# Three 256-column products into one set of PSUM columns in place of a 512-column and a 256-column product, and another place in SBUF for the operand xs

### What does this kernel compute?

```python
def squared_relu_mlp(h, w_up, w_down):                 # hidden width 8192
    return jnp.square(jax.nn.relu(h @ w_up)) @ w_down

def reference(x, ...):
    for layer in range(DEPTH):                         # DEPTH = 2
        h = rms_norm(x, g[0])
        if layer % 2 == 0:
            mix = even_mixer(h, ...)   # h @ w_in (attention + gated DeltaNet), then @ w_out
        else:
            mix = odd_mixer(h, ...)    # h @ w_in (Griffin recurrent block), then @ w_out
        x = x + rms_norm(mix, g[1])
        h = rms_norm(x, g[2])
        x = x + rms_norm(squared_relu_mlp(h, w_up[layer], w_down[layer]), g[3])
    return x
```

### What was edited?

Wide blocks make the three products of a narrow block, into two banks of their set (`half(s)`). With no right half left, the copy to `lowp` and the addition go; VectorE reads PSUM once, in the scaling (`scaled`) or, in the down stages, in the copy to `y` or the sum with `y`. `xs` moves behind `cols`, `con` and `eps_col`, so that it begins 576 bytes past a multiple of 2048, as `ms`, `hid` and `xbs` do.

```diff
         x = sb("x", [P, KT, T])
+        cols = sb("cols", [P, NCOLS])
+        con = sb("con", [P, NCONST])
+        eps_col = sb("eps_col", [P, 1])[:, 0:1]
         xs = sb("xs", [P, KT, 2, T], F32R)
         lowp = sb("lowp", [P, 2, BT, T])
-        cols = sb("cols", [P, NCOLS])
-        con = sb("con", [P, NCONST])
...
-        eps_col = sb("eps_col", [P, 1])[:, 0:1]
...
+        def half(s):
+
+            return ps[:, 4 * s:4 * s + 2, :].rearrange("p b (j t) -> p (b j) t", j=2)
...
-            def copy_low(q, done, B, s):
-
-                act.wait_ge(S("slots_free"), SLOTS * q + done + SLOTS)
-                ACTIVATE(lowp[:, s], ps[:, 4 * s:4 * s + 4, T:2 * T], ACT.Copy).then_inc(S("low_copied"), 1)
...
-                copy_low(2 * b, PP_IN, b, b % 2)
...
-            def add_parts(out, B, s):
-
-                low = B + 1 if isinstance(B, int) and B < EVEN_ATT else B + 1 - NARROW
-                dve.wait_ge(S("low_copied"), low)
-                V.tensor_tensor(out, ps[:, 4 * s:4 * s + 4, 0:T], lowp[:, s], ALU.add).then_inc(S("sets_free"), 1)
+            def scaled(out, B, s, pairs_done):
+
+                narrow_ready(B, pairs_done)
+                V.tensor_tensor(out, half(s), tokens(r_pre[:, :]), ALU.mult).then_inc(S("sets_free"), 1)
                 dve.wait_ge(S("sets_free"), B + 3)
...
                     dst = y[:, 4 * b:4 * b + 4]
-                    add_parts(dst if part == 0 else ev[:, :, :], B0 + b, s)
+                    narrow_ready(B0 + b, starts[phase][0] + pairs * (b + 1))
+                    if part == 0:
+                        V.tensor_copy(dst, half(s)).then_inc(S("sets_free"), 1)
+                    else:
+                        V.tensor_tensor(dst, dst, half(s), ALU.add).then_inc(S("sets_free"), 1)
+                    dve.wait_ge(S("sets_free"), B0 + b + 3)
                     if part == 1:
-                        V.tensor_tensor(dst, dst, ev[:, :, :], ALU.add).then_inc(S("y_ready"), 1)
-                        dve.wait_ge(S("y_ready"), 4 * SECOND[phase] + b + 1)
+                        dve.sem_inc(S("y_ready"), 1)
...
-                    add_parts(ev[:, :, :], B0 + b, s)
                     if isinstance(b, int) and b == 0 and UPS[phase] % 2 == 0:
                         rstd(name + "_pre", r_pre)
-                    link(V.tensor_tensor(ev[:, :, :], ev[:, :, :], tokens(r_pre[:, :]), ALU.mult))
+                    scaled(ev[:, :, :], B0 + b, s, starts[phase][0] + PP_IN * (b + 1))
...
                     for j in range(BT):
-                        MM(ps[:, 4 * s + j, :], wH[:, slot, kk, j * P:(j + 1) * P], xhl,
-                           start=first and kk == 0, stop=False)
-                        mm = MM(ps[:, 4 * s + j, 0:T], wL[:, slot, kk, j * P:(j + 1) * P], xhl[:, 0, :],
-                                start=False, stop=last and kk == PAIR - 1)
+                        out, w_ = half(s)[:, j], slice(j * P, (j + 1) * P)
+                        MM(out, wH[:, slot, kk, w_], xhl[:, 0, :], start=first and kk == 0 and j % 2 == 0, stop=False)
+                        MM(out, wH[:, slot, kk, w_], xhl[:, 1, :], start=False, stop=False)
+                        mm = MM(out, wL[:, slot, kk, w_], xhl[:, 0, :], start=False,
+                                stop=last and kk == PAIR - 1 and j % 2 == 1)
```

More of the change, by code:

```diff
@@ L649, in out_phase @@
                             extra(p)
-                    copy_low(q, pairs, 0, (s0 + b) % 2)
                     if squares:
@@ L675, in block_ @@
                     splits(q0 + 2 * b, 0, PP_IN - 1, PP_IN)
-                    copy_low(q0 + 2 * b, PP_IN, 0, s)
                     act.wait_ge(S("relu_done"), n0 + b + 1)
@@ L721, in _ @@
                         std("odd_pre", r_pre, 1 - s)
-                    if p == PP_IN - 1:
-                        copy_low(0, p0 + PP_IN * (b + 1), 0, s)
                     splits(0, p0 + PP_IN * b + p, 0, 1)
@@ L763, in _ @@
                 for p in range(10):
-                    if p == 9:
-                        copy_low(0, p0 + 10 * (it + 1), 0, (B0 + 3 * it + 2) % 2)
                     splits(0, p0 + 10 * it + p, 0, 1)
@@ L907, in att_block @@
             def att_block(b):
-                part = att[:, 4 * b:4 * b + 4]
-                add_parts(part, b, b % 2)
                 if b == 0:
@@ L913, in att_block @@
                     link(V.reciprocal(r_col, r_col))
-                last = V.tensor_tensor(part, part, tokens(r_pre[:, :]), ALU.mult)
+                scaled(att[:, 4 * b:4 * b + 4], b, b % 2, PP_IN * (b + 1))
                 if b == EVEN_ATT - 1:
-                    last.then_inc(S("att_done"), 1)
+                    dve.sem_inc(S("att_done"), 1)
             for b in range(EVEN_ATT):
@@ L1208, in two_ @@
                         block_(2 * i + 2 + u, (s0 + u) % 2)
-                fori(dve, chain, UP_BLOCKS // 2 - 1, 2, two_)
+                fori(dve, chain, UP_BLOCKS // 2 - 1, 0, two_)
             def mlp(l, name, following):
@@ L1248, in odd_conv @@
                         dve.wait_ge(S("xb_ready"), b)
-                    add_parts(zpo[:, :, 3:3 + T], Bx0 + b, (Bx0 + b) % 2)
-                    link(V.tensor_tensor(zpo[:, :, 3:3 + T], zpo[:, :, 3:3 + T], tokens(r_pre[:, :]), ALU.mult))
+                    scaled(zpo[:, :, 3:3 + T], Bx0 + b, (Bx0 + b) % 2, px0 + PP_IN * (b + 1))
                 if step < 4:
@@ L1272, in gate_branch @@
             def gate_branch(it):
-                add_parts(ge[:, :, :], Bg0 + it, (Bg0 + 3 * it + 2) % 2)
-                V.tensor_tensor(ge[:, :, :], ge[:, :, :], tokens(r_pre[:, :]), ALU.mult).then_inc(S("ge_ready"), 1)
+                scaled(ge[:, :, :], Bg0 + it, (Bg0 + 3 * it + 2) % 2, pg0 + 10 * (it + 1))
+                dve.sem_inc(S("ge_ready"), 1)
             def gated(it):
```

### What does the profiler show before the change?

One profiled execution on the slowest core, in us unless ns is written; L12 is line 12 of the kernel. 1 busy time (PEld: TensorE's weight loads), 2 busy tenths in 40 slices (PEclk: granted clock), 3 DMA queues, 4 the chain that ended last, 5 costly groups with the idle time before them and its releaser, 6 DMA issues.

```text
span 2395.0 us, 36535 instructions
## 1 busy us (share of the span) xinstructions
PE 2292.5 (96%) x14062; PEld 2036.2 (85%) x14062; DVE 1423.4 (59%) x1485; ACT 1073.7 (45%) x1198; POOL 107.9 (5%) x54
## 2 busy tenths in 40 slices
PE   8998999997999999999998999997999999999996
PEld 6898999996888888888887788886888888888885
DVE  5575556447665444665455887757665444665444
ACT  4354334244444343444444468644444343444442
POOL 1000200202000000000010100011000000000010
PEclk9998999998999999999999999998999999999998
DMA  8732223242555555545544454552555555545552
GB/s 216 246 131 97 97 103 118 99 168 105 185 179 198 186 186 187 185 171 199 187 173 149 142 191 165 187 184 107 191 174 196 184 186 188 186 169 200 186 175 105
DMA packets 109137, 400.13 MB, mean 167 GB/s; under 512 B 12096, under 2 KB 12240, under 8 KB 108912
## 3 DMA queue, kind: packets, MB, share of 16 engines
q1 hardware_dynamic: 107280, 390.30, 46.3%
q0 software_dynamic: 1760, 8.46, 1.8%
HBM read 393.20 MB, written 5.24 MB: 166 GB/s over the span
## 4 chain that ended last, share of the span: by engine, by line
PE 87%; DVE 8%; ACT 2%; DMA 2%; issue 1%; POOL 0%; SPq 0%; ACTq 0%; DVEq 0%; POOLq 0%
PE ps L1339 47%; PE ps L1341 24%; PE ps L1399 3%; PE ps L1400 3%; PE ps L1401 3%; DVE wL L812 2%; DMA raw<-w_stream 2%; DVE x L858 1%; ACT wH L423 1%; PE ps L1557 1%; PE ps L1570 1%; PE ps L1569 1%; PE ps L1381 1%; DVE xs L833 1%; PE ps L1509 0%
## 5 line engine op out<-in xcount | busy, mean ns | idle before, releaser
L812 DVE TENSOR_TENSOR wL<-raw,wH 128x1024 fp32r<-128x1024 f32 x736 | 902.5, 1238 | 841.5 <-ACT wH L423 839.7
L423 ACT ACTIVATE wH<-raw 128x1024 fp32r<-128x1024 f32 x736 | 769.7, 1057 | 1009.5 <-PE ps L1341 742.2
L1339 PE MATMUL ps<-xs,wH 128*128 128x512 f32 x2752 | 988.6, 403 | 44.7 <-DVE xs L833 33.9
L1341 PE MATMUL ps<-xs,wL 128*128 128x256 f32 x2752 | 779.7, 283 | 0.0
L1339 PE MATMUL ps<-hid,wH 128*128 128x512 f32 x2048 | 723.8, 397 | 0.0
L1339 PEld LDWEIGHTS ps<-xs,wH 128*128 128x128 f32 x2752 | 525.3, 191 | 179.9 <-issue 42.5
L1341 PE MATMUL ps<-hid,wL 128*128 128x256 f32 x2048 | 575.5, 281 | 0.0
L1341 PEld LDWEIGHTS ps<-xs,wL 128*128 128x128 f32 x2752 | 528.4, 192 | 0.1
L1339 PEld LDWEIGHTS ps<-hid,wH 128*128 128x128 f32 x2048 | 385.0, 188 | 95.1
L1341 PEld LDWEIGHTS ps<-hid,wL 128*128 128x128 f32 x2048 | 384.4, 188 | 0.0
L1399 PE MATMUL ps<-xs,wH 128*128 128x256 f32 x512 | 151.3, 296 | 0.0
(11 more groups left out here) (290 smaller groups left out, 1796.9 us busy)
## 6 DMA issues: line engine op xcount, KB each, us to landing
raw<-w_stream SPq DMA_DIRECT2D x736, 512.0 KB, 3.3
bias_rows<-arena POOLq DMA_DIRECT2D x1, 3072.0 KB, 36.2
x<-x_t SPq DMA_DIRECT2D x4, 512.0 KB, 11.1
x<-bias_rows POOLq DMA_DIRECT2D x1, 2048.0 KB, 12.3
x<-x_t POOLq DMA_DIRECT2D x1, 2048.0 KB, 8.9
out_t<-x SPq DMA_DIRECT2D x4, 512.0 KB, 2.8
con<-shape_constants POOLq DMA_DIRECT2D x1, 640.0 KB, 8.6
arena<-arena POOLq DMA_DIRECT2D x2, 128.0 KB, 2.6
```

Source lines behind the costliest of these rows:

```text
L423: ACTIVATE(wH[:, s], raw[:, s].rearrange("p (k n) -> p k n", k=PAIR), ACT.Copy).then_inc(S("hi_ready"), 1)
L812: V.tensor_tensor(wL[:, s], raw[:, s].rearrange("p (k n) -> p k n", k=PAIR), wH[:, s].bitcast(F32), ALU.subtract).then_inc(S("lo_ready"), 1)
L1339: MM(ps[:, 4 * s + j, :], wH[:, slot, kk, j * P:(j + 1) * P], xhl, start=first and kk == 0, stop=False)
L1341: mm = MM(ps[:, 4 * s + j, 0:T], wL[:, slot, kk, j * P:(j + 1) * P], xhl[:, 0, :], start=False, stop=last and kk == PAIR - 1)
```

### How fast was the old version?

| | |
|---|---|
| time, median of 3 (lowest to highest) | 2397.29 us (2396.51 to 2397.6) |
| span of the profiled execution | 2395.0 us |
| TensorE busy (products) | 2292.5 us, 96% |
| weight loads busy | 2036.2 us, 85% |
| VectorE busy | 1423.4 us, 59% |
| ScalarE busy | 1073.7 us, 45% |
| granted TensorE clock, mean | 0.980 of full |
| weights read | 736 transfers of 512 KB, 166 GB/s of reading over the span |

### What did the forecast say?

TensorE was taken to bound the up and down blocks, time being steps times pitch. Terms of 61 us (steps), 6 us (existing xs triples) and 6 us (norms) made 73, rounded to 70: 2327 us, 8 in 10 between 2308 and 2372.

### Faster or slower?

The edit saved 0.97% of the run time.

The changed kernel took 2370.6 us, median of 12 runs (2359.79 to 2394.88), against 2397.42 us before (2390.43 to 2401.82, 12 runs): a ratio of 0.9903, 95% interval 0.9879 to 0.9926. That is 27 us less, where 70 had been forecast. The profiled execution took 2386.67 us, with a span of 2384.9 us, so it is one of the longer runs, and it is 10.1 us shorter than the profiled one of before. The run times of the changed kernel spread over 35 us; those of before spread over 11.

The account below looks back on a forecast made before the run.

Parts of the forecast that it names:

- direction and bound: Up and down blocks, 900 to 1100 us: TensorE always busy at full granted clock; faster by over 0.2% at chance 0.89.
- I take the 0.341 us of ms for all, since xs moves to the offset that ms has: All 5056 wide steps, as three 256-column products, take the pitch read with ms: 0.012 us less each, 61 us.
- the offset of `xs` matters: Triples with xs: 0.35 to 0.36 us at its present place, 0.341 us once xs has the offset of ms.
- the triples with `xs` that exist already: 512 existing triples with xs: up to 0.02 us gained each, 10 us, part lost in waits, say 6 us.
- the ends of stages: Before the statistics of three norms: ScalarE's copy goes, VectorE's sum shrinks, 2 us each, 6 us; mid-stage both are hidden.
- a third weight load per step: Each changed step: the only addition, fitting under the products as in the rows of ms; no separate cost given.
- The rival: 0.341 us belongs to the stage of ms; all triples take 0.36 us, 2426 us; slower by over 0.2%: chance 0.08.

### Why was the prediction wrong on the size?

**Right: direction and bound.** The forecast was faster by 70 us, to 2327; measured were 27 us, 2370.6. TensorE bounds the up and down stages, and the time there is the number of steps (a triple of products each) times their pitch: in the kernel before and in the changed one, TensorE is busy all of the time in windows of 140 to 200 us of these stages, at full granted clock.

**Wrong: "I take the 0.341 us of ms for all, since xs moves to the offset that ms has".** This was the term of 61 us, 5056 steps that were to take 0.341 us in place of 0.353. In the up and down stages of the changed kernel, which hold 4096 of them, they took 0.353 us behind the first blocks, so that this part of the term came to nothing. A triple of 256-column products has two paces at this offset, 340.0 and 353.3 ns. The forecast read the quick one from two rows and took it for the price. The even layer of the kernel before held the other one as well, with the same operand `ms` of the narrow blocks at the same offset: by the distances between starts, 160 of its 256 triples took 340 ns and 69 took 353. One such stretch is 70 us ahead of the rows that were read:

```profile
452.58 0.28 PE L1399 MATMUL ps<-ms,wH 128*128 128x256 f32 x1
452.70 0.28 PE L1400 MATMUL ps<-ms,wH 128*128 128x256 f32 x1
452.82 0.28 PE L1401 MATMUL ps<-ms,wL 128*128 128x256 f32 x1
452.93 0.28 PE L1399 MATMUL ps<-ms,wH 128*128 128x256 f32 x1
...
453.64 0.28 PE L1399 MATMUL ps<-ms,wH 128*128 128x256 f32 x1
```

Three triples from 452.58 to 453.64 are 0.353 us each. The old wide step took 353.3 ns too, so a slow triple gains nothing over it.

**The main cause of the outcome.** In the profiled execution of the changed kernel all triples of both MLPs behind their first block, some 3980, ran at 353.3 ns (but for those in a short stall), the pitch of before, and only parts of the even and odd layers at 340.0. That is 3980 x 13.3 ns = 53 us that did not come, and a stall of 7.4 us makes 60: the profiled execution gained 10.1 us and not 70. With eight short products put once into the stream behind each of three norms (they cost 5 us together, 24 x 2 entries of 0.111 us), and nothing else changed, both MLPs ran at 340.0 ns and the kernel took 2329.6 us, 71 us less than the kernel before in the same comparison (2400.9). With one such product at the same places it took 2372.7 us; the 43 us between the two are the pace and, for some 7 us, a stall that the run with eight lacks. So the gain that was forecast is there, and most of it was lost to the pace that TensorE had fallen into. That the result of eight lies 3 us from the forecast of 2327 is partly luck: the added products and a slow stretch in the odd layer cost some us each, and the forecast had neither.

**Right: the offset of `xs` matters.** With `xs` put back at its old offset, and the rest of the change kept, its triples took 0.359 us by count and 360.0 ns by starts, and the kernel 2384.8 us. The move by itself, with the wide steps of before, gave 5 us (2391.8 us), where the forecast had 6 us for the triples with `xs` that exist already. They gained 7, and the first up stage, whose wide steps went from 346.7 to 353.3 ns, lost 4, so that this agreement is in part luck. What failed is the step from "the offset is needed" to "the offset is enough".

**Right: the ends of stages.** The forecast had 6 us for the copy out of PSUM that goes and the sum that shrinks, 2 us before each of three norms. The stretch from the last down stage to the end is 3.0 us shorter, and the one over the first MLP's closing norm 3.7 us. TensorE's wait for ScalarE's squares before its sums fell from 10.3 to 4.7 us over the kernel, in three waits each time. The size holds.

**Not in the sum: the stall of 7.4 us** where the first down loop jumps back, with four loads of instructions in 11 us. The forecast counted a third weight load per step and not the instructions; the trace has 46510 instructions instead of 36535. That the loads cause the stall is not shown; in the down stages the two stood together in every trace that had either.

**The rival** said that the pace belongs to the stage of `ms`, which gives 2426 us at 0.36 us per triple. It is out in both parts: streams at 0.36 were seen at the old place of the operand alone, and the run with products before every block had 340.0 and 353.3 ns in neighbouring blocks of one stage.

**Open.** What in the entry decides the pace is not settled. Both profiles of the changed kernel show 353.3 ns in the MLPs, but they are of longer runs (2386.7 and 2387.7 us): nine of the twelve that give the median lie between 2359.8 and 2375.3 us. So the 53 us are shown for the profiled executions, and for the median, 43 us above the forecast, the split is not known. With one added product the pace changed at the stall, from 353.3 to 340.0 ns; an MLP of 1990 triples at the other pace is 1990 x 13.3 ns = 26 us. That the spread of the run times comes from stages dealt otherwise is argued from this and was not seen in a trace of a short run.

### What carries over to other kernels?

Before a pitch read in one stage is used for thousands of instructions elsewhere, read it at several places of the same form, behind different neighbours; if two values come out, the forecast has two outcomes and needs a chance for each. When a change of TensorE's stream brings less than its count says, compare starts over hundreds of products, stage by stage, with the pace that the form reaches elsewhere: durations (281 against 276 ns) barely show a loss of 4%. A few short products at the entry of a long stage were worth 26 us or nothing in this kernel, by their number, and no rule for the number was found.

### What did the runs show of the hardware?

- TensorE at full granted clock ran a stream of 256-column fp32r products, a weight load before each, at 340.0 or at 353.3 ns per three, with nothing between, as long as the moving operand began 576 bytes past a multiple of 2048. It kept the slow pace for 700 us and the quick one for 685, through loops and changes of operand, and left it only at other products (short float32 ones, products with other shapes), at a wait or a stall, or where the operand changed to or from `xs` at its old place. A stall did not always change it: in the changed kernel itself the pace was 353.3 before and after the one at 839 us.
- The place of the moving operand changed the pace: with `xs` 128 bytes past a multiple of 2048 bytes 360.0 ns, with it 576 bytes past 340.0 or 353.3. Only these two places were tried, and the weights `wH` and `wL` too begin 128 bytes past such a multiple, so whether the offset itself counts or the distance to the weights was not tested. The wide form, 512 and 256 columns, was at 353.3 with either, and at 346.7 in one up stage of the kernel before.
- The Trainium skill, page "TensorE: Matmul & The Clock Gate", section "Back-to-back issue gap", gives the gap of an isolated product as columns / 2.4 + 2.5 ns; for 256 columns that would be an estimate of 109.2 ns, 327.5 for three. The formula is for an isolated product, which no run here has; the streams of this case stayed above it, at 113.3 or 117.8 ns per product, and for them the measurement decides.
- The same page of the Trainium skill, section "Step-by-step: what each phase is for", says that weights and moving data are read through two independent ports, so that loading the next weights takes nothing from the reading of the moving data. No run here shows this either way: the place of `xs` changed the pace, 360.0 against 340.0 or 353.3 ns, and what it collides with, if anything, was not tested.
